# Output projection and first norm of three tiles issued during the mixer instead of after it, in a hybrid decoder layer

## The chip, the cores and the metric

One Trainium2 chip with 8 cores. Each core computes one sequence of the batch (BATCH = 8), and all cores run the same program. The metric is the device time of the slowest core in microseconds (us).

## The reference, cut to what matters

One layer (DEPTH = 1) on 16 meta tokens and 4096 real tokens of 1024 features; the outputs of the meta tokens are dropped.

```python
h = layer_norm(concat([meta, x]), ln_in_g, ln_in_b)
# mixer: one input projection of 2320 columns, two head groups, one output projection
proj = h @ w_in + b_in
q_s, k_s, v_s, q_g, k_g, v_g, r_g, g_lr = split(proj)
o_s = sliding_window_gqa(q_s, k_s, v_s, sinks)      # SWA: window 128, 8 heads on 2 kv heads
log_g = log_sigmoid(g_lr @ w_gate_lr2 + b_gate_lr2) / 16
o_g = chunked_gla(q_g, k_g, v_g, log_g)             # GLA: 4 heads with a running state
o_g = rms_norm(o_g, gla_norm_g) * silu(r_g)
mix = concat([o_s, o_g]) @ w_out
h = layer_norm(ALPHA * h + mix, ln1_g, ln1_b)
# FFN, 1024 -> 2816 -> 1024
h = layer_norm(ALPHA * h + (silu(h @ w_ffn_gate) * (h @ w_ffn_up)) @ w_ffn_down, ln2_g, ln2_b)
```

## The kernel before

A sequence is cut into 8 blocks of 512 tokens, a block into 4 tiles (j = 0 to 3) of 128 tokens. All instructions are written out by a Python program. Each engine has one queue and works through it in the order in which the program issued; waits on semaphores are derived from the buffers that an operation reads and writes. So the order in which the generators below are stepped is the order of every queue.

The parts for one block:

- `mixer_head(b)`: input norm and transposes of the four tiles (8 yields, 30 units), `m_qk` with Q, K, V of the attention (11 yields, 3.3 units), then `m_gla` and `m_swa`, which `merge` steps alternately. A yield carries an estimate of its cost, here called units. `m_gla` has 7 sections a tile with 13.2 units: V, G, K products (1.0), gate (3.0), decay with TRI1 (1.5), q and k products (2.5), scores A (0.7), output, state and norm (3.0), r gate and OGT (1.5). They are called g1 to g28 below, g1 to g7 for tile 0. `m_swa` has 2 sections for each of 2 kv heads a tile: scores with exponentials (3.0), then PV, division and OST (2.0); they are called s1 to s16. The order is g1, s1, g2, s2, ..., g16, s16, g17, ..., g28. They use the PSUM banks PB0 to PB3.
- `ffn(b)`: 44 steps on PB4 to PB7. 22 steps of gate and up products (16 matmuls each, then ScalarE's tanh and two VectorE operations through the one buffer SGF), then 22 steps of the down product (8 matmuls). The last addition of the halves to H is line 773.
- `post_f(b)`: 27 steps behind the FFN: loads x of tiles 0 and 1 of the next block again into XT0 and XT1 (which lie in AT, the FFN's activations), and takes the second norm of the four tiles of H and the input norm of the two x tiles through statistics, ScalarE's normalization (L798), VectorE's gain (L802) and GpSimd's bias (L805). Each H tile is then stored by a DMA that GpSimd issues.
- `tails(b)`: output projection of the four tiles (16 matmuls each, into all eight banks), addition of ALPHA times the input (L858: XT0, XT1 and, for tiles 2 and 3, the input norm's own buffers XS0 and XS1), norm of the four tiles, transposes (L421) into HT1, the FFN's input. The next FFN needs all four tiles of HT1.

`interleave` joins them: after each yield of the next block's mixer it issues FFN steps as long as nf/44 <= units/(F_FRAC x 126); once the FFN is issued, it takes 3 steps of `post_f` after each mixer yield. `tails` follows when all is issued. The prologue does the same for block 0 without an FFN, with one step of each extra generator (the weight conversions `casts`, `post_f`) after each mixer yield.

```python
while fl and nf / 44.0 <= nm / (F_FRAC * NM_UNITS):
    fl = step(gf); nf += 1
if not fl:
    for i, g in enumerate(extras):
        for _k in range(3 if gf is not None else 1):
```

Of the kernel before, what the change touches and what calls it, by code (L numbers as in the profile page):

```python
# [10 lines left out]
ALU = mybir.AluOpType  # L11
# [6 lines left out]
ALPHA = 2.0 ** 0.25  # L18
# [177 lines left out]
def _build(nblk, debug=False, stage=99):  # L196
# [25 lines left out]
    with ExitStack() as es:  # L222
# [86 lines left out]
        def bl(*names):  # L309
            return [B[n] for n in names]  # L310
# [46 lines left out]
        def casts_more():  # L357
            return iter(())

        def casts():  # L360
            for fc in range(NFC):
                for m, w in enumerate((w_fg, w_fu)):
                    P.dma("pool", wgu_s[fc, :, m, :, :], w[:, fc * 128:(fc + 1) * 128].rearrange("(k p) n -> p k n", p=128),
                          writes=bl(f"wgu_s{fc}"))
                yield 1
            for hf in range(2):
                for s in range(11):
                    P.dma("pool", wd_s[hf, s], w_fd[s * 256:(s + 1) * 256, hf * 512:(hf + 1) * 512]
                          .rearrange("(f p) n -> p f n", p=128), writes=bl(f"wd_s{hf}_{s}"))
                    yield 1  # L370
# [63 lines left out]
        def mm_group(e, out_ap, pairs):  # L434
            n = len(pairs)
            for idx, (l, r) in enumerate(pairs):
                i = e.matmul(out_ap, lhsT=l, rhs=r, start=(idx == 0), stop=(idx == n - 1))  # L437
            return i
# [69 lines left out]
        def merge(g1, g2):  # L508
# [3 lines left out]
            while live[0] or live[1]:  # L512
# [4 lines left out]
                        live[i] = False  # L517
                i ^= 1

        def mixer_head(b):  # L520
            def tick():
                return 1
            if b > 0:
                P.op("act", lambda e: e.activation(out=KST[0:64, :, 0:128], in_=KST[0:64, :, 512:640], func=AF.Copy),
                     reads=bl("KST3"), writes=bl("KSTp"))
                P.op("dve", lambda e: e.tensor_copy(out=VS[:, 0, :], in_=VS[:, 4, :]), reads=bl("VS3"), writes=bl("VSp"))
            for j in range(4):
                T = 4 * b + j
                xs, xb = ln_in_tile(T)
                if debug:  # L530
                    P.dma("pool", dbg_h0[T * 128:(T + 1) * 128, :], xs[:, :], reads=xb)
                yield 6.0
                transpose_tile(xs, xb, HT0, bl(f"HT0_{j}"), j, (0, 1))
                yield 1.5
            yield from m_qk(b)
            yield from merge(m_gla(b), m_swa(b))
            if debug:
                P.dma("pool", dbg_o[b, :, 0:4, :], OST[:], reads=bl(*[f"OST{j}" for j in range(4)]))
                P.dma("pool", dbg_o[b, :, 4:8, :], OGT[:], reads=bl(*[f"OGT{j}" for j in range(4)]))

        def m_gla(b):
            def tick():
                return 1
            for j in range(4):
# [104 lines left out]
                for hh in range(4):  # L649
                    P.op("dve", lambda e, hh=hh, tc=tc: e.scalar_tensor_tensor(  # L650
                        out=OGT[:, hh, tc], in0=PB[3][:, hh * 128:(hh + 1) * 128], scalar=BCOL[:, 18 + hh:19 + hh],
                        in1=SGM[:, hh * 128:(hh + 1) * 128], op0=ALU.add, op1=ALU.mult),
                        reads=bl("PB3", "BCOL", "GB"), writes=bl(f"OGT{j}"))
                yield 1.5
        def m_qk(b):
            def mvs(e):
# [26 lines left out]
        def m_swa(b):  # L683
            def tick():
                return 1
            for j in range(4):
                T = 4 * b + j
                tc = slice(j * 128, (j + 1) * 128)
                for k in range(2):
# [27 lines left out]
                    def mpv(e, k=k, j=j, T=T, ptc=ptc, ptp=ptp):  # L717
# [18 lines left out]
                        out=OST[:, 2 * k:2 * k + 2, tc], in0=PB[3][:, 0:256].rearrange("p (a q) -> p a q", a=2),  # L736
                        in1=RDEN[:, 0:256].rearrange("p (a q) -> p a q", a=2), op=ALU.mult),
                        reads=bl("PB3", "RDEN"), writes=bl(f"OST{j}"))
                    yield 2.0

        def ffn(b):
# [67 lines left out]
        def post_f(b):  # L809
            items = []  # L810
            if b >= 0:
                for j in range(4):
                    items.append((H[:, j, :], bl(f"H{j}"), 4, j))
            if b + 1 < nblk:
                for j in range(2):
                    T = 4 * (b + 1) + j
                    P.dma("sp", XT[j], x[T * 128:(T + 1) * 128, :], writes=XTB[j])
                    items.append((XT[j], XTB[j], 0, None))
            yield 1
            stats = []  # L820
            for (t, tb, gi, j) in items:
                stats.append(ln_a(t, tb))
                yield 1
            for (L, lb) in stats:
                ln_b(L, lb)
            yield 1
            for (L, lb) in stats:
                ln_c(L, lb)
            yield 1
            for (t, tb, gi, j), (L, lb) in zip(items, stats):  # L830
                ln_n(t, tb, L, lb)
                yield 1
            for (t, tb, gi, j) in items:
                ln_g(t, tb, gi)
                yield 1
            for (t, tb, gi, j) in items:
                ln_bias(t, tb, gi)
                if j is not None:
                    T = 4 * b + j
                    P.dma("pool", out[T * 128:(T + 1) * 128, :], H[:, j, :], reads=bl(f"H{j}"))  # L840
                yield 1

        def tails(b):
            XA = [(XT[0], XTB[0]), (XT[1], XTB[1]), (XS[0][:, :], bl("XS0")), (XS[1][:, :], bl("XS1"))]
            for j in range(4):
                tc = slice(j * 128, (j + 1) * 128)
                for hf in range(2):
                    cs = slice(hf * 512, (hf + 1) * 512)
                    pbi = 2 * j + hf
                    P.op("pe", lambda e, tc=tc, cs=cs, pbi=pbi: mm_group(e, PB[pbi][:, :],  # L850
                         [((OST[:, kk, tc] if kk < 4 else OGT[:, kk - 4, tc]), W_OUT[:, kk, cs]) for kk in range(8)]),
                         reads=bl(f"OST{j}", f"OGT{j}", "W_OUT"), writes=bl(f"PB{pbi}"))
            for j in range(4):
                xs, xb = XA[j]
                for hf in range(2):
                    cs = slice(hf * 512, (hf + 1) * 512)
                    pbi = 2 * j + hf
                    P.op("dve", lambda e, j=j, cs=cs, pbi=pbi, xs=xs: e.scalar_tensor_tensor(  # L858
                        out=H[:, j, cs], in0=xs[:, cs], scalar=ALPHA, in1=PB[pbi][:, :], op0=ALU.mult, op1=ALU.add),
                        reads=xb + bl(f"PB{pbi}"), writes=bl(f"H{j}"))  # L860
            items = [(H[:, j, :], bl(f"H{j}"), 2) for j in range(4)]
            stats = [ln_a(t, tb) for (t, tb, gi) in items]
            for (L, lb) in stats:
                ln_b(L, lb)
            for (L, lb) in stats:
                ln_c(L, lb)
            for (t, tb, gi), (L, lb) in zip(items, stats):
                ln_n(t, tb, L, lb)
            for (t, tb, gi) in items:
                ln_g(t, tb, gi)  # L870
            for (t, tb, gi) in items:
                ln_bias(t, tb, gi)
            for j in range(4):
                T = 4 * (b + 1) + j
                if debug:
                    P.dma("pool", dbg_h1[T * 128:(T + 1) * 128, :], H[:, j, :], reads=bl(f"H{j}"))
                transpose_tile(H[:, j, :], bl(f"H{j}"), HT1, bl(f"HT1_{j}"), j, (2 * j, 2 * j + 1))
# [3 lines left out]
                pass  # L881

        NM_UNITS = 126.0
        F_FRAC = 0.75

        def step(g):
            try:
# [5 lines left out]
        def interleave(gm, gf, extras):  # L893
            nm = nf = 0
            fl = gf is not None
            el = [True] * len(extras)
            if gm is not None:
                for w in gm:
                    nm += float(w)
                    while fl and nf / 44.0 <= nm / (F_FRAC * NM_UNITS):  # L900
                        fl = step(gf)
                        nf += 1
# [3 lines that stand above are left out]
                                if el[i]:  # L906
                                    el[i] = step(g)
            while fl:
                fl = step(gf)
            for i, g in enumerate(extras):  # L910
                while el[i]:
                    el[i] = step(g)

        interleave(mixer_head(0), None, [casts(), casts_more(), post_f(-1)])
        tails(-1)
        ckpt(2)
        for b in range(nblk):
            gm = mixer_head(b + 1) if b + 1 < nblk else None
            interleave(gm, ffn(b), [post_f(b)])
            if b + 1 < nblk:  # L920
                tails(b)
        print("sbuf bytes remaining", nc.sbuf_bytes_remaining)
        P.finish()
        P.emit()
# [26 lines left out]
```

How the kernel before makes its waits and increments, by code:

```python
                def f(e):  # L126
                    for waits, fn, inc in self.q[name]:
                        for t in waits:
                            e.wait_ge(t.sem, t.val)
                        if fn is not None:
                            ins = fn(e)
                            ins.then_inc(inc[0], inc[1])
```

## Time and profile before

| | |
|---|---|
| median of 3 runs | 3261.6 us (3259.23 to 3271.1) |
| profiled execution | 3269.97 us, span of its slowest core 3268.3 us |
| TensorE (PE) busy | 2213.0 us, 68% of the span |
| VectorE (DVE) busy | 1227.2 us, 38% |
| ScalarE (ACT) busy | 886.5 us, 27% |
| GpSimd (POOL) busy | 511.0 us, 16% |
| chain that ended last | PE 52%, DVE 16%, issue 10%, ACT 9%, DMA 8%, POOL 3% |

The chain is followed back from the last instruction: at each step to what released it. Shares of the whole span are averages over stages that repeat eight times, so the rows below take one block's period apart.

### The profile page before, as it was taken

The page shows a single profiled execution, that of the slowest core. Times are in us where ns is not written, and L with a number is a line of the kernel's source. Part 1 is how long each engine was busy: PE and PEld are TensorE (multiplying, and loading weights), DVE is VectorE, ACT ScalarE, POOL GpSimd, SP SyncE. Part 2 cuts the span into 40 slices and gives each one's busy share as a digit, 9 for nine tenths or more (in the row PEclk, how much of TensorE's full clock was granted, in tenths as well). Part 3 has the DMA queues.
Part 4 walks back from the last instruction along what each step waited for, and adds up shares of the span by engine and source line. Part 5 has one row for each costly group of instructions (what it writes and reads, how often), then busy time and mean ns, then how long its engine had stood idle before and what let it go on. Part 6 is the DMA issues. An engine that isn't in the chain of part 4 may idle for free.

```text
span 3268.3 us, 35788 instructions; the slowest of 8 cores (3240.0 to 3268.3 us)
## 1 busy us (share of the span) xinstructions
PE 2213.0 (68%) x11766; PEld 1131.2 (35%) x11766; DVE 1227.2 (38%) x1944; ACT 886.5 (27%) x1574; POOL 511.0 (16%) x345
## 2 busy tenths in 40 slices
PE   0130667886589856886589856886588756985595
PEld 0020343343344333443344333442344333442331
DVE  0120325235442255335442355325442345335432
ACT  0020223322232233322232233322332233323211
POOL 0033302012110122012110122012110122012101
PEclk9965668997699868987699868987699868997797
DMA  7067602221031102211031102211031102211032
GB/s 133 26 74 68 82 3 84 74 65 49 26 117 62 55 27 84 75 62 52 26 116 61 56 26 84 79 61 55 20 116 62 55 26 97 76 57 62 1 139 87
DMA packets 120548, 210.86 MB, mean 65 GB/s; under 512 B 55944, under 2 KB 62105, under 8 KB 120367
## 3 DMA queue, kind: packets, MB, share of 16 engines
q1 hardware_dynamic: 61938, 167.64, 15.2%
q0 software_dynamic: 58432, 40.93, 7.8%
q8 instruction: 101, 1.65, 0.2%
q14 instruction: 77, 0.63, 0.1%
HBM read 215.91 MB, written 34.08 MB: 76 GB/s over the span
## 4 chain that ended last, share of the span: by engine, by line
PE 52%; DVE 16%; issue 10%; ACT 9%; DMA 8%; POOL 3%; DVEq 1%; ACTq 0%; SPq 0%; POOLq 0%
PE PB L437 29%; PE PB L766 10%; DMA wgu_s<-w_ffn_gate 3%; PE PB L629 2%; DVE LST L783 2%; POOL H L805 2%; DVE LST L782 2%; DMA BCOL<-b_in 1%; DVE AT L802 1%; PE PB L569 1%; ACT GB L644 1%; DVE OGT L650 1%; DVE SGF L752 1%; PE PB L452 1%; PE PB L730 1%
## 5 line engine op out<-in xcount | busy, mean ns | idle before, releaser
L437 PE MATMUL PB<-HT,WGU 128*128 128x512 bf16 x2816 | 661.4, 392 | 74.1 <-DVE SGF L752 43.3
L437 PEld LDWEIGHTS PB<-HT,WGU 128*128 128x128 bf16 x2816 | 275.2, 100 | 438.8 <-issue 156.4
L437 PE MATMUL PB<-HT,W_IN 128*64 128x128 bf16 (+3 forms) x3776 | 393.9, 276 | 21.6 <-DVE OST L735 20.3
L766 PE MATMUL PB<-WD,AT 128*128 128x512 bf16 x1408 | 376.7, 416 | 23.9 <-DVE H L773 14.7
L437 PEld LDWEIGHTS PB<-HT,W_IN 128*64 128x64 bf16 (+2 forms) x3776 | 305.2, 123 | 132.4 <-issue 59.9
L805 POOL TENSOR_TENSOR H<-H,LNC 128x1024 f32<-128x1024 f32 x64 | 179.7, 2823 | 829.1 <-DVE H L802 828.6
L703 POOL TENSOR_TENSOR PT<-PT,MCUR 128x512 bf16<-128x512 bf16 x64 | 74.3, 1161 | 1244.2 <-ACT PT L702 1244.2
L752 DVE SCALAR_TENSOR_TENSOR SGF<-SGF,PB 128x512 f32<-128x512 f32 x176 | 121.1, 688 | 368.8 <-ACT SGF L751 366.4
L766 PEld LDWEIGHTS PB<-WD,AT 128*128 128x128 bf16 x1408 | 137.1, 105 | 236.2 <-issue 125.5
L734 DVE RECIPROCAL RDEN<-PB 128x256 f32<-128x256 f32 x64 | 112.5, 1758 | 262.7 <-PE PB L730 262.7
L751 ACT ACTIVATE SGF<-PB 128x512 f32<-128x512 f32 x176 | 105.1, 597 | 315.5 <-PE PB L437 193.0
L421 PE MATMUL PB<-IDENT,H 128*128 128x128 f32 x256 | 60.8, 417 | 152.4 <-POOL H L805 150.8
L400 POOL TENSOR_TENSOR XS<-XS,LNC 128x1024 f32<-128x1024 f32 (+1 forms) x33 | 77.6, 2352 | 539.2 <-DVE XS L398 539.2
L437 PE MATMUL PB<-W_IN,HT 128*128 128x128 bf16 (+2 forms) x768 | 127.2, 326 | 49.3 <-DVE OGT L650 32.6
L802 DVE TENSOR_TENSOR H<-H,LNC 128x1024 f32<-128x1024 f32 x64 | 131.6, 2109 | 19.9 <-ACT H L798 19.9
L702 ACT ACTIVATE PT<-PB 128x512 bf16<-128x512 f32 x64 | 38.2, 597 | 360.1 <-PE PB L693 357.3
L754 DVE SCALAR_TENSOR_TENSOR AT<-SGF,PB 128x512 bf16<-128x512 f32 x176 | 121.1, 688 | 38.6 <-PE PB L437 23.3
L720 PE MATMUL PB<-PT,VS 128*64 128x256 bf16 x128 | 41.4, 323 | 124.5 <-POOL PT L703 74.5
L629 PE MATMUL PB<-SQ,ONESF 128*128 128x512 f32 x64 | 62.8, 1083 | 85.9 <-ACT SQ L628 85.9
L452 PE MATMUL PB<-GB,TRI 128*128 128x256 f32 (+1 forms) x66 | 34.5, 620 | 122.1 <-ACT GB L450 122.1
L627 ACT ACTIVATE SBF<-S 64x512 bf16<-64x512 f32 x32 | 20.1, 629 | 330.2 <-DVE S L625 330.2
L421 PEld LDWEIGHTS PB<-IDENT,H 128*128 128x128 f32 x256 | 49.7, 221 | 165.0 <-issue 165.0
(145 smaller groups left out, 2738.6 us busy)
## 6 DMA issues: line engine op xcount, KB each, us to landing
WGU<-wgu_s SPq DMA_DIRECT2D x176, 512.0 KB, 3.3
WD<-wd_s SPq DMA_DIRECT2D x176, 256.0 KB, 2.6
XS<-x SPq DMA_DIRECT2D x32, 512.0 KB, 4.5
out<-H POOLq DMA_DIRECT2D x32, 512.0 KB, 2.9
AT<-x SPq DMA_DIRECT2D x16, 512.0 KB, 5.0
wgu_s<-w_ffn_gate POOLq DMA_DIRECT2D x22, 256.0 KB, 5.5
wgu_s<-w_ffn_up POOLq DMA_DIRECT2D x22, 256.0 KB, 4.9
wd_s<-w_ffn_down POOLq DMA_DIRECT2D x22, 256.0 KB, 9.3
```

What stands on the lines that cost most here:

```text
L400: P.op("pool", lambda e: e.tensor_tensor(out=dst, in0=dst, in1=LNC[0:np_, gi + 1, :], op=ALU.add), reads=wb + bl("LNC"), writes=wb)
L421: i = e.transpose(out=PB[pb][:, k * 128:(k + 1) * 128], in_=src[:, kk * 128:(kk + 1) * 128], identity=IDENT[:])
L437: i = e.matmul(out_ap, lhsT=l, rhs=r, start=(idx == 0), stop=(idx == n - 1))
L629: P.op("pe", lambda e: e.matmul(PB[0][:, :], lhsT=ONESF[:, :], rhs=SQ[:, :], start=True, stop=True), reads=bl("SQ", "CONST"), writes=bl("P ...
L703: P.op("pool", lambda e: e.tensor_tensor(out=PT[:, 0, :].rearrange("p (g q) -> p g q", g=4), in0=PT[:, 0, :].rearrange("p (g q) -> p g q", ...
L734: P.op("dve", lambda e: e.reciprocal(out=RDEN[:, 0:256], in_=PB[3][:, 256:512]), reads=bl("PB3"), writes=bl("RDEN"))
L751: P.op("act", lambda e, pg=pg: e.activation(out=SGF[:], in_=PB[pg][:, :], func=AF.Tanh, scale=0.5), reads=bl(f"PB{pg}"), writes=bl("SGF"))
L752: P.op("dve", lambda e, pg=pg: e.scalar_tensor_tensor(out=SGF[:], in0=SGF[:], scalar=1.0, in1=PB[pg][:, :], op0=ALU.add, op1=ALU.mult), re ...
L754: P.op("dve", lambda e, fc=fc, pu=pu: e.scalar_tensor_tensor(out=AT[:, fc, :], in0=SGF[:], scalar=0.5, in1=PB[pu][:, :], op0=ALU.mult, op1 ...
L766: i = e.matmul(PB[4 + j][:, :], lhsT=AT[:, fc, j * 128:(j + 1) * 128], rhs=WD[wb][:, sub, :], start=(fc == 0), stop=(fc == NFC - 1))
L802: P.op("dve", lambda e: e.tensor_tensor(out=t, in0=t, in1=LNC[:, gi, :], op=ALU.mult), reads=tb + bl("LNC"), writes=tb)
L805: P.op("pool", lambda e: e.tensor_tensor(out=t, in0=t, in1=LNC[:, gi + 1, :], op=ALU.add), reads=tb + bl("LNC"), writes=tb)
```

## The change

`tails_early(b)` is a generator that stands behind `post_f(b)` in the extras (`chain`). For tiles 0, 1 and 2 in turn it waits until the mixer has issued both OGT and OST of the tile (`prog`), and then issues the tile's tail in six steps, on PB4 and PB5 or PB6 and PB7. `tails` does what is left, tile 3. F_FRAC goes from 0.75 to 0.6. The prologue gets `tails_early` too.

```diff
+        prog = {"gla": 0, "swa": 0, "next": 0}
+
         def mixer_head(b):
+            prog["gla"] = prog["swa"] = 0
...
+                prog["gla"] = j + 1
...
+                    if k == 1:
+                        prog["swa"] = j + 1
...
+        def tails_early(b):
...
+            prog["next"] = 0
+            while prog["next"] < 3:
+                j = prog["next"]
+                if min(prog["gla"], prog["swa"]) <= j:
+                    yield 0
+                    continue
...
+                pbs = (4, 5) if j % 2 == 0 else (6, 7)
+                for hf in range(2):
+                    cs = slice(hf * 512, (hf + 1) * 512)
+                    pbi = pbs[hf]
+                    P.op("pe", lambda e, tc=tc, cs=cs, pbi=pbi: mm_group(e, PB[pbi][:, :],
...
+                    yield 0
+                    P.op("dve", lambda e, j=j, cs=cs, pbi=pbi, xs=xs: e.scalar_tensor_tensor(
...
+                t, tb = H[:, j, :], bl(f"H{j}")
+                L, lb = ln_a(t, tb)
+                yield 0
+                ln_b(L, lb)
+                ln_n(t, tb, L, lb)
+                yield 0
+                ln_g(t, tb, 2)
+                ln_bias(t, tb, 2)
+                yield 0
...
+                transpose_tile(H[:, j, :], bl(f"H{j}"), HT1, bl(f"HT1_{j}"), j, pbs)
+                prog["next"] = j + 1
+                yield 0
...
-        def tails(b):
+        def tails(b, start=0):
...
-            for j in range(4):
+            for j in range(start, 4):
...
-        F_FRAC = 0.75
+        F_FRAC = 0.6
...
-        interleave(mixer_head(0), None, [casts(), casts_more(), post_f(-1)])
-        tails(-1)
+        interleave(mixer_head(0), None, [casts(), chain(post_f(-1), tails_early(-1))])
+        tails(-1, prog["next"])
...
-            gm = mixer_head(b + 1) if b + 1 < nblk else None
-            interleave(gm, ffn(b), [post_f(b)])
             if b + 1 < nblk:
-                tails(b)
+                interleave(mixer_head(b + 1), ffn(b), [chain(post_f(b), tails_early(b))])
+                tails(b, prog["next"])
+            else:
+                interleave(None, ffn(b), [post_f(b)])
```

## Rows read from the trace of the kernel before

**Rows 1.** The cores: span and mean granted clock of the slowest.
```profile
core 2: 3268.3 us, clock 0.823
```
**Rows 2.** The chain that ended last, in order of time: start, us, what.
```profile
600.69 29.18 PE PB L437 x160
...
1602.35 8.81 PE PB L437 x40
...
2799.23 29.18 PE PB L437 x160
```
**Rows 3.** Stretches of one period: length, then busy time by engine, clock, DMA.
```profile
1268.60:1336.20 67.60, 57.62 (x257) 26.18 (x258) 33.22 (x52) 27.49 (x41) 9.41 (x4) 0.92 0.37 130
...
1365.20:1468.00 102.80, 87.51 (x439) 40.09 (x436) 29.30 (x48) 26.83 (x47) 11.36 (x10) 0.88 0.20 62
1468.00:1503.20 35.20, 31.85 (x205) 15.73 (x204) 9.31 (x16) 7.07 (x12) 4.54 (x4) 0.90 0.22 75
1503.20:1561.50 58.30, 26.58 (x138) 14.56 (x139) 42.73 (x58) 17.96 (x39) 19.49 (x12) 0.62 0.09 37
1561.50:1596.30 34.80, 22.45 (x176) 16.90 (x175) 9.31 (x22) 9.92 (x18) 0.00 (x0) 0.70 0.00 0
...
1610.30:1638.90 28.60, 8.38 (x37) 6.44 (x36) 19.34 (x27) 11.19 (x22) 12.10 (x4) 0.58 0.13 50
```
**Rows 4.** Timeline of VectorE, end of the FFN: start, us, instruction.
```profile
1507.09 2.47 DVE L773 SCALAR_TENSOR_TENSOR H<-H,PB 128x512 f32<-128x512 f32 x4
```
**Rows 5.** Timeline of TensorE, end of the FFN; in brackets the idle before, releaser.
```profile
1468.01 1.90 PE L766 MATMUL PB<-WD,AT 128*128 128x512 bf16 x8
...
1501.27 1.89 PE L766 MATMUL PB<-WD,AT 128*128 128x512 bf16 x8
1507.32 0.27 PE L720 MATMUL PB<-PT,VS 128*64 128x256 bf16 x1 [4.16 <-DVE OGT L650]
...
1510.81 4.49 PE L437 MATMUL PB<-W_IN,HT 128*128 128x512 bf16 x16
```
**Rows 6.** Timeline of TensorE, last GLA tile, tails and start of the FFN.
```profile
1570.99 1.03 PE L437 MATMUL PB<-W_IN,HT 128*128 128x256 bf16 x8 [3.90 <-DVE OGT L650]
...
1627.04 1.94 PE L421 MATMUL PB<-IDENT,H 128*128 128x128 f32 x8 [15.89 <-POOL H L805]
...
1635.93 1.68 PE L421 MATMUL PB<-IDENT,H 128*128 128x128 f32 x8 [0.37 <-POOL H L805]
1638.86 7.07 PE L437 MATMUL PB<-HT,WGU 128*128 128x512 bf16 x32 [1.26 <-DVE VS L526]
```
**Rows 7.** Timeline of VectorE in the tails: last addition, statistics of two tiles.
```profile
1611.32 0.69 DVE L858 SCALAR_TENSOR_TENSOR H<-XS,PB 128x512 f32<-128x512 f32 x1 [1.04 <-PE PB L437]
1611.93 0.69 DVE L782 BATCH_NORM_STATS2 LST<-H 128x6 f32<-128x512 f32 x1
...
1613.90 0.68 DVE L782 BATCH_NORM_STATS2 LST<-H 128x6 f32<-128x512 f32 x1
```
**Rows 8.** Timeline of ScalarE in the tails: table load and normalization.
```profile
1614.06 1.28 ACT L790 ACT_TABLE_LOAD   x1 [14.48 <-DVE LST L785]
...
1620.78 4.62 ACT L798 ACTIVATE H<-H,LST 128x1024 f32<-128x1024 f32 x4
```
**Rows 9.** Instructions of three lines: count, then ns min/median/max, first and last start.
```profile
L802 DVE TENSOR_TENSOR H<-H,LNC x64: 1212/1416/3652, 517.3 to 3252.6; 128x1024 f32<-128x1024 f32 x64
...
L805 POOL TENSOR_TENSOR H<-H,LNC x64: 2349/3196/3341, 518.6 to 3259.9; 128x1024 f32<-128x1024 f32 x64
...
L623 DVE TENSOR_TENSOR S<-S,EBL x32: 673/674/4802, 346.7 to 3046.5; 64x512 f32<-64x512 f32 x32
```
**Rows 10.** Timeline of TensorE in the prologue: starts of g11, g15 and g21.
```profile
390.57 5.73 PE L437 MATMUL PB<-HT,W_IN 128*64 128x128 bf16 x64
...
426.73 3.82 PE L437 MATMUL PB<-W_IN,HT 128*128 128x512 bf16 x16
...
456.06 3.62 PE L437 MATMUL PB<-HT,W_IN 128*128 128x128 bf16 x32
```

More of the change, by code:

```diff
@@ L841, in post_f @@
                 yield 1
-        def tails(b):
+        def tails_early(b):
             XA = [(XT[0], XTB[0]), (XT[1], XTB[1]), (XS[0][:, :], bl("XS0")), (XS[1][:, :], bl("XS1"))]
-            for j in range(4):
+            prog["next"] = 0
[4 more added lines that the diff above has]
+                    continue
+                tc = slice(j * 128, (j + 1) * 128)
+                xs, xb = XA[j]
+                pbs = (4, 5) if j % 2 == 0 else (6, 7)
[3 more added lines that the diff above has]
+                    P.op("pe", lambda e, tc=tc, cs=cs, pbi=pbi: mm_group(e, PB[pbi][:, :],
+                         [((OST[:, kk, tc] if kk < 4 else OGT[:, kk - 4, tc]), W_OUT[:, kk, cs]) for kk in range(8)]),
+                         reads=bl(f"OST{j}", f"OGT{j}", "W_OUT"), writes=bl(f"PB{pbi}"))
+                    yield 0
+                    P.op("dve", lambda e, j=j, cs=cs, pbi=pbi, xs=xs: e.scalar_tensor_tensor(
+                        out=H[:, j, cs], in0=xs[:, cs], scalar=ALPHA, in1=PB[pbi][:, :], op0=ALU.mult, op1=ALU.add),
+                        reads=xb + bl(f"PB{pbi}"), writes=bl(f"H{j}"))
+                t, tb = H[:, j, :], bl(f"H{j}")
[7 more added lines that the diff above has]
+                yield 0
+                T = 4 * (b + 1) + j
+                if debug:
+                    P.dma("pool", dbg_h1[T * 128:(T + 1) * 128, :], H[:, j, :], reads=bl(f"H{j}"))
+                transpose_tile(H[:, j, :], bl(f"H{j}"), HT1, bl(f"HT1_{j}"), j, pbs)
+                prog["next"] = j + 1
+                yield 0
+        def tails(b, start=0):
+            XA = [(XT[0], XTB[0]), (XT[1], XTB[1]), (XS[0][:, :], bl("XS0")), (XS[1][:, :], bl("XS1"))]
+            for j in range(start, 4):
                 tc = slice(j * 128, (j + 1) * 128)
@@ L852, in tails @@
                          reads=bl(f"OST{j}", f"OGT{j}", "W_OUT"), writes=bl(f"PB{pbi}"))
-            for j in range(4):
+            for j in range(start, 4):
                 xs, xb = XA[j]
@@ L860, in tails @@
                         reads=xb + bl(f"PB{pbi}"), writes=bl(f"H{j}"))
-            items = [(H[:, j, :], bl(f"H{j}"), 2) for j in range(4)]
+            items = [(H[:, j, :], bl(f"H{j}"), 2) for j in range(start, 4)]
             stats = [ln_a(t, tb) for (t, tb, gi) in items]
@@ L872, in tails @@
                 ln_bias(t, tb, gi)
-            for j in range(4):
+            for j in range(start, 4):
                 T = 4 * (b + 1) + j
@@ L912, in interleave, with chain @@
                     el[i] = step(g)
-        interleave(mixer_head(0), None, [casts(), casts_more(), post_f(-1)])
-        tails(-1)
+        def chain(*gens):
+            for g in gens:
+                yield from g
+        interleave(mixer_head(0), None, [casts(), chain(post_f(-1), tails_early(-1))])
+        tails(-1, prog["next"])
         ckpt(2)
         for b in range(nblk):
-            gm = mixer_head(b + 1) if b + 1 < nblk else None
-            interleave(gm, ffn(b), [post_f(b)])
             if b + 1 < nblk:
-                tails(b)
+                interleave(mixer_head(b + 1), ffn(b), [chain(post_f(b), tails_early(b))])
+                tails(b, prog["next"])
+            else:
+                interleave(None, ffn(b), [post_f(b)])
         print("sbuf bytes remaining", nc.sbuf_bytes_remaining)
```

## The prediction

> **What bounds the kernel now.** I read the cores first: the profiled core is the slowest one and runs at a mean granted clock of 0.823 [rows 1]. The profiled execution took 3269.97 us, 8.4 above the median of 3261.6; I work out differences in the trace and put them on the median.
>
> The chain of waits shows a pattern: the run of 160 matmuls of the Q and K projections comes 7 times, from 600.69 to 2799.23 [rows 2], so one period is (2799.23 - 600.69)/6 = 366.4 us. The change acts on 7 such periods and once in the prologue, so 1 us per period is 7 us, and 0.5% (16 us, about what a measurement can tell from no change) is 2.3 us per period.
>
> The stretches of one period [rows 3] show three kinds of time. From 1268.6 to 1503.2 the FFN fills TensorE: it is busy 57.6 of 67.6, 87.5 of 102.8 and 31.9 of 35.2 us. From 1503.2 to 1596.3 the mixer runs without the FFN and TensorE is busy 26.6 of 58.3 and 22.5 of 34.8 us, at 0.62 and 0.70 of the clock. From 1596.3 to 1638.9 the tails run: the output projection first, and then from 1610.3 TensorE does 8.4 us of work in 28.6. That last stretch is what the change attacks.
>
> **Which step lands where.** A mixer pass adds up to 30 (input norm) + 3.3 (Q, K, V) + 52.8 (GLA) + 40 (SWA) = 126.1 units. The 44th FFN step is issued once the units reach 43/44 of F_FRAC x 126: 92.3 before, 73.9 after. Counting GLA and SWA sections alternately from 33.3, that is at g14 (92.7) before and g10 (75.0) after. The trace bears out the count: the last FFN additions (L773) start on VectorE at 1507.09 [rows 4], right where g14's last OGT operation releases the PV matmuls of s14 at 1507.32 [rows 5]. After the change post_f's 27 steps go, three a section, into s10 to s14; tile 0's six steps follow in g15 and s15, tile 1's in g16 and s16; tile 2 waits for g21 and takes g21 and g22; tile 3 stays in tails. So three tiles do get their tails early.
>
> The grain matters. In s15 the three steps are: small ScalarE operations and normalization; VectorE gain and GpSimd bias; transposes. No mixer section stands between the start of the norm's application and the transposes, and the transposes stand in TensorE's queue ahead of the gate matmul of g16. TensorE keeps its order: at 1507.32 it had waited 4.16 us for OGT with the PV matmuls at its head, while the g15 matmuls behind them, whose first half needs only HT0 and PB2, ran at 1510.81 [rows 5]. By the Trainium skill ("TensorE: Matmul & The Clock Gate", Part 2, step-by-step) only weight loads are pulled ahead and matmuls stay in program order; the trace agrees. If matmuls could pass, the three early tails would cost TensorE's work alone, the first rival below.
>
> **One tile's tail, serial.** 40 output-projection matmuls take 8.81 [rows 2], so a tile's 16 take 3.5 at the upper clock. Behind them: addition 0.69 [rows 7] and a gap, 0.75; four statistics operations, 2.0 (1611.93 to the next tile's at 1613.9); table load 1.28 [rows 8] and three small ScalarE operations, 2.4 with gaps; normalization 4.62/4 = 1.16, with its gap 1.25; gain 1.21 at least [rows 9], 1.3 with its gap; bias 2.35, 2.4 with its gap; 0.4 to the transposes. Sum 10.5. The eight transposes take 1.94 (1627.04) at the lower clock [rows 6].
>
> The gain: from tile 3's first output-projection matmuls to the next FFN there were 1638.86 - 1602.35 = 36.5 us. One tile alone takes 3.5 + 10.5 + (1638.86 - 1635.93 =) 2.9 = 16.9. Gain **19.6**.
>
> The cost is what each early tail holds TensorE up. The projection runs at about the clock that this stretch has: 3.5/0.62 = 5.6 for tiles 0 and 1, 3.5/0.70 = 5.0 for tile 2.
> - Tile 0: 5.6 + 10.5 + 1.9, less 1.0 (s15's scores run inside, an estimate from the 3.5 of twelve PV matmuls), less 1.3 (the table load moves here from g16): 15.7.
> - Tile 1: 5.6 + 9.2 (no load) + 1.9, less 3.5 of s16's PV (1507.32 to 1510.81 [rows 5]): 13.2.
> - Tile 2: 5.0 + 10.5 + 1.9, less 1.3 for the load, less 1.1 for the second half of g22's matmuls, which stood behind OGT before too [rows 6]: 15.0.
>
> Sum **44**. With the projection wholly at the upper clock it is 38; wholly at the lower, 49. Queued behind the waiting transposes are the gate (g16), the TRI1 product (g17) and the gate (g23), and behind each of these the whole GLA chain, which has no other cover there. Early tails minus gain: **+24.4** per period.
>
> **The moved FFN.** Four more gate/up steps fall into the input-norm stage (18 instead of 14), at 7.07/2 = 3.54 each [rows 6]: 14.2. From g1 to s10 there are 2 gate/up and 22 down steps instead of 6 and 13; with a down step at 1.90 [rows 5] that is 48.9 instead of 45.9. Together 17 us of TensorE. The two stretches have 10.0 and 15.3 us idle [rows 3], so the bounds are 0 and +17. Idle there is mostly waits for SGF, which more steps of the same kind don't all fill: +10.
>
> From g11 on, the nine down steps are gone (1468.01 the first, 1501.27 the last [rows 5]; 9 x 1.9 = 17 us of work). What uncovered sections take the prologue shows: g11 to g15 36.2 (390.57 to 426.73), g15 to mrg of tile 2 29.3 (to 456.06) [rows 10]. Before, g15 to that mrg took 1561.5 - 1510.8 = 50.7, so post_f costs 21.4 there. Moved to s10 to s14 it costs the same again if nothing changes: 36.2 + 21.4 + 29.3 = 86.9 instead of 93.5 - 1.8 = 91.7, a gain of 4.8. Following the queues section by section, post_f's six gains now stand ahead of g14's OGT operations, but statistics and normalizations fall beside waits on PV and S32: a gain of 12. I take -9; bounds 0 and -14. The moved FFN nets **+1** (-14 to +17 with the extremes together).
>
> SP's queue: the x loads of post_f are issued after the last WD load as before, and the next XS0 load, which waited for tile 2's addition, comes earlier; nothing waits for it longer. POOL: post_f's six biases take 14 to 20 us (2.35 to 3.34 each [rows 9]) and their four output transfers stand between them; tile 0's first addition, which needs XT0's bias, comes by the walk about 25 us after the first bias starts. If that cover is short, VectorE waits, and all behind it; I leave this out of the sum.
>
> **Prologue.** There one extra step goes into each section, so six sections lie over each tail. I count the projection at the lower clock (7), the transposes 1.9 and about 1 us of wait each, 3 x 10 - 19.6 = **+10**, bounds -10 and +25.
>
> **Sum.** 7 x (24.4 + 1) + 10 = 188. 3261.6 + 188 = **3450** (3458 for the profiled execution).
>
> **Rivals.** *The early tails are hidden (faster).* For: TensorE stands idle 31.7 us between 1503.2 and 1561.5 [rows 3], and VectorE is busy 42.7 of the 58.3. If the mixer would be waiting anyway, a tail costs only 5.4 us of matmuls (3.5 + 1.9): 16.2 - 19.6 = -3.4, and with the moved FFN at -2 instead of +1, -5.4 a period; with the prologue at 0 that is 3224. It decides once the three together hold TensorE for less than 19.6, 6.5 each. Against: VectorE's load there is post_f, which has moved on by g15, and the mixer's next instruction stands behind the transposes. 0.08.
>
> *It cancels (same).* The moved FFN at its lower bound, -14, and the projection near the upper clock (38 - 19.6 = +18): +4 a period, and with the prologue at its -10 that is 28 - 10 = 18: 3280, at the edge of no change. 0.05.
>
> *VectorE and GpSimd hold each other up.* L623 takes 0.674 in the median and 4.80 at most [rows 9]. If each early bias held such an operation for 4.1, that is 3 x 4.1 x 7 = 86 more: 3536. Against: in s15, s16 and g22 no VectorE operation with both inputs in SBUF is queued at that place. 0.04. The Trainium skill ("SBUF — State Buffer", "SBUF: two separate sides") makes this an exclusive lock against a GpSimd operation that reads SBUF; the rows agree.
>
> **Chances.** My forecast, slower because three tails stand serially in TensorE's order, 0.83. Its own range: tails +18 to +29, moved FFN -8 to +8, so about +10 to +35 a period, 3335 to 3515. Left out of that are the first two rivals (0.13), the third (0.04) and the forecast's edges (0.03): 0.2 together, so it stands as the range. Slower by over 0.5% is forecast and third rival: 0.87; within it 0.05; faster 0.08.
>
> **What would show it.** In the new profile the idle before the transposes (L421 of H, releaser POOL L805) comes four times a period, at 8 to 10 us for three of them within the mixer; from tile 3's projection to the next FFN there are 17 us instead of 36.5; the input-norm stage grows by about 10 us, and the stretch without FFN to some 180 us at a clock of 0.6. I am wrong if transposes wait under 3 us each, if the input-norm stage doesn't grow, or if g11 to s14 take over 60 us because XT0's bias comes late.

## The result

The changed kernel takes 3500.8 us (median) against 3261.6 of the kernel before in the same series, 239 us more; the ratio is 1.0733, 95% interval 1.071 to 1.0756. The prediction was 3450, 3335 to 3515, slower. These medians and all comparisons below leave out the executions in which one die ran at a lower granted clock.

Line numbers move with the change: the gain L802 is L808 in the changed kernel, the bias L805 is L811, L623 is L626, L647 is L650 and the OGT operation L650 is L653.

The profile after first, the page's busy times of the slowest core (profiled execution, 3502.2 us):

```profile
span 3500.7 us, 35628 instructions; the slowest of 8 cores (3473.8 to 3500.7 us)
...
PE 2235.8 (64%) x11603; PEld 1141.1 (33%) x11766; DVE 1205.0 (34%) x1944; ACT 873.3 (25%) x1560; POOL 500.9 (14%) x345
```

The engines are busy about as long as before; the span is 232 us longer than that of the kernel before's profiled execution, so what came is waiting. The chain's QK run (47 matmuls, with the FFN step beside it) gives the period: (3028.39 - 645.20)/6 = 397.2 us, 30.8 more than before.

```profile
645.20 9.69 PE PB L437 x47
...
3028.39 9.69 PE PB L437 x47
```

The stretches of one period: the first two shown are cut where [rows 3] are cut, the third begins with g11 and ends with s14, and the rest are cut at the r gate of tile 2, the gate of tile 3, its r gate and the next FFN (length; busy time of PE, PEld, DVE, ACT, POOL; granted clock, DMA share, GB/s):

```profile
1341.60:1421.10 79.50, 70.66 (x314) 32.23 (x321) 38.21 (x59) 29.87 (x45) 9.40 (x4) 0.95 0.37 133
...
1450.40:1550.20 99.80, 85.71 (x438) 38.66 (x444) 25.83 (x44) 21.86 (x41) 11.34 (x10) 0.91 0.19 61
1550.20:1609.60 59.40, 22.60 (x145) 12.02 (x146) 44.22 (x52) 18.85 (x39) 22.01 (x14) 0.60 0.09 36
1609.60:1667.00 57.40, 32.47 (x172) 19.18 (x174) 20.21 (x35) 11.31 (x22) 6.94 (x4) 0.68 0.00 0
1667.00:1695.50 28.50, 13.69 (x72) 8.54 (x71) 8.33 (x16) 7.80 (x13) 2.34 (x1) 0.68 0.15 55
1695.50:1715.60 20.10, 12.97 (x96) 8.89 (x96) 5.32 (x13) 3.42 (x8) 0.00 (x0) 0.67 0.01 2
1715.60:1744.40 28.80, 10.74 (x56) 6.85 (x56) 8.02 (x16) 8.10 (x14) 2.34 (x1) 0.68 0.00 0
```

The input-norm stage grew from 67.6 to 79.5, the stage from g1 to s10 fell from 102.8 to 99.8. From the end of s10's PV to the next FFN it takes 194.2 us, now without any FFN step; before it was 1638.9 - 1468.0 = 170.9, with nine down steps in the first 35.2. The four waits on GpSimd's bias that answer to the one of 15.89 in [rows 6] are in TensorE's timeline (brackets: idle before, releaser):

```profile
1613.90 1.03 PE L437 MATMUL PB<-W_OUT,OST 128*128 128x512 bf16 x4
...
1628.31 1.94 PE L421 MATMUL PB<-IDENT,H 128*128 128x128 f32 x8 [10.04 <-POOL H L811]
1630.18 1.22 PE L446 MATMUL PB<-WG,GLR 32*128 32x256 f32 x2
...
1648.46 1.94 PE L421 MATMUL PB<-IDENT,H 128*128 128x128 f32 x8 [7.31 <-POOL H L811]
1650.33 1.97 PE L572 MATMUL PB<-TRI,GB 128*64 128x128 f32 x8
...
1667.05 3.62 PE L437 MATMUL PB<-HT,W_IN 128*128 128x128 bf16 x32
1676.94 1.49 PE L437 MATMUL PB<-W_OUT,OST 128*128 128x512 bf16 x3 [6.27 <-DVE OGT L653]
...
1693.68 1.94 PE L421 MATMUL PB<-IDENT,H 128*128 128x128 f32 x8 [8.54 <-POOL H L811]
1695.55 1.22 PE L446 MATMUL PB<-WG,GLR 32*128 32x256 f32 x2
...
1715.58 3.56 PE L437 MATMUL PB<-HT,W_IN 128*128 128x128 bf16 x32
1725.40 1.49 PE L437 MATMUL PB<-W_OUT,OST 128*128 128x512 bf16 x3 [6.27 <-DVE OGT L653]
...
1741.47 1.94 PE L421 MATMUL PB<-IDENT,H 128*128 128x128 f32 x8 [10.80 <-POOL H L811]
1744.42 9.64 PE L437 MATMUL PB<-HT,WGU 128*128 128x512 bf16 x31 [1.01 <-DVE VS L529]
```

The gate (1630.18), the TRI1 product (1650.33) and the gate of the last tile (1695.55) each start right behind the transposes that waited 10.04, 7.31 and 8.54 us. Over the run the transposes of H have 32 such waits, 273.3 us in all, against 150.8 in the kernel before.

A second thing stands on VectorE and GpSimd between g13 and g14. VectorE's timeline, then GpSimd's:

```profile
1580.52 10.99 DVE L808 TENSOR_TENSOR H<-H,LNC 128x1024 f32<-128x1024 f32 x4
1591.43 7.20 DVE L808 TENSOR_TENSOR AT<-AT,LNC 128x1024 f32<-128x1024 f32 x2
1598.56 5.40 DVE L650 SCALAR_TENSOR_TENSOR GB<-GB,SQ 128x512 f32<-128x512 f32 x1
1604.06 1.71 DVE L653 SCALAR_TENSOR_TENSOR OGT<-PB,BCOL,GB 128x128 bf16<-128x128 f32 x4
```
```profile
1598.75 4.64 POOL L811 TENSOR_TENSOR AT<-AT,LNC 128x1024 f32<-128x1024 f32 x2
```

post_f's six gains take 18.2 us (six at the 1.21 of [rows 9] would be 7.3; in the kernel before they took 14.5), and L650, 0.69 elsewhere, takes 5.40 while GpSimd works through two biases. s14's PV matmuls behind them, at 1605.92, waited 20.53 us instead of the 4.16 of [rows 5]. That is not all loss, since post_f stood behind these matmuls before. Of the signs named in the prediction, a late bias of XT0 did not show: the biases end at 1603.39, and tile 0's first addition runs at 1615.97, released by its projection. But g11 to s14 took 59.4, close to the 60 named for it, with these long gains in it.

### The profile page after: what moved, and what is told of

Same layout as the page of the kernel before. It is cut to its first block, busy times and chain, and to the rows that moved or that the text cites. A ratio compares the mean times of both kernels' runs of the same rounds, so it can differ in the third digit from the quotient of the medians.

```text
span 3500.7 us, 35628 instructions; the slowest of 8 cores (3473.8 to 3500.7 us)
## 1 busy us (share of the span) xinstructions
PE 2235.8 (64%) x11603; PEld 1141.1 (33%) x11766; DVE 1205.0 (34%) x1944; ACT 873.3 (25%) x1560; POOL 500.9 (14%) x345
## 4 chain that ended last, share of the span: by engine, by line
PE 51%; DVE 16%; ACT 10%; issue 8%; DMA 8%; POOL 4%; another core or an unknown queue 2%; DVEq 0%; ACTq 0%; SPq 0%; POOLq 0%
PE PB L437 31%; PE PB L772 8%; DMA wgu_s<-w_ffn_gate 4%; DVE H L808 3%; POOL H L811 2%; PE PB L421 2%; PE PB L632 2%; DVE LST L789 2%; ACT H L804 2%; DVE LST L788 1%; DMA BCOL<-b_in 1%; DVE AT L808 1%; PE PB L572 1%; DMA WGU<-wgu_s 1%
## 5 line engine op out<-in xcount | busy, mean ns | idle before, releaser
L437 PE MATMUL PB<-HT,WGU 128*128 128x512 bf16 x2746 | 645.1, 391 | 81.4 <-DVE SGF L758 39.2
L772 PE MATMUL PB<-WD,AT 128*128 128x512 bf16 x1348 | 362.2, 411 | 17.9 <-DVE H L779 2.7
L811 POOL TENSOR_TENSOR H<-H,LNC 128x1024 f32<-128x1024 f32 x64 | 158.2, 2471 | 1035.4 <-DVE H L808 1034.8
L421 PE MATMUL PB<-IDENT,H 128*128 128x128 f32 x256 | 62.1, 423 | 273.3 <-POOL H L811 273.3
L437 PE MATMUL PB<-W_OUT,OST 128*128 128x512 bf16 x231 | 86.5, 507 | 113.2 <-DVE OGT L653 113.2
L808 DVE TENSOR_TENSOR H<-H,LNC 128x1024 f32<-128x1024 f32 x64 | 111.5, 1772 | 76.4 <-ACT H L804 76.4
L437 PE MATMUL PB<-W_IN,HT 128*128 128x128 bf16 (+2 forms) x760 | 116.0, 312 | 3.5 <-PE PB L734 2.3
L431 DVE CAST HT<-PB 128x512 bf16<-128x512 f32 x64 | 44.2, 690 | 192.9 <-PE PB L421 151.6
```

Of the source, the lines that this page charges most:

```text
L421: i = e.transpose(out=PB[pb][:, k * 128:(k + 1) * 128], in_=src[:, kk * 128:(kk + 1) * 128], identity=IDENT[:])
L772: i = e.matmul(PB[4 + j][:, :], lhsT=AT[:, fc, j * 128:(j + 1) * 128], rhs=WD[wb][:, sub, :], start=(fc == 0), stop=(fc == NFC - 1))
L808: P.op("dve", lambda e: e.tensor_tensor(out=t, in0=t, in1=LNC[:, gi, :], op=ALU.mult), reads=tb + bl("LNC"), writes=tb)
L811: P.op("pool", lambda e: e.tensor_tensor(out=t, in0=t, in1=LNC[:, gi + 1, :], op=ALU.add), reads=tb + bl("LNC"), writes=tb)
```

## The experiments

Two suspects: the transposes waiting at the head of TensorE's queue, or the moved FFN with post_f's new place. The first four runs tell them apart.

**F_FRAC alone**, in the kernel before.

```diff
-        F_FRAC = 0.75
+        F_FRAC = 0.6
```

> The kernel before with F_FRAC 0.6 alone: no early tails. Theory (what costs is the three transposes waiting at the head of TensorE's queue): the moved FFN costs what the two traces leave for it, +9 us a period up to s10 and -5.5 from there to tile 2's r gate, so +3.5 a period, some 25 us: ratio to before 1.004 to 1.012. Rival (the moved FFN and post_f's new place are the main cost): +20 us a period or more, ratio 1.045 or more.

Measured: ratio 1.0051 (1.0031 to 1.0071), 17 us, 2.4 us a period if all of it is put on the seven periods. The moved FFN alone is not the cause. s14's PV waits there too, for the same OGT:

```profile
1524.52 0.39 PE L720 MATMUL PB<-PT,VS 128*64 128x256 bf16 x1 [15.97 <-DVE OGT L650]
```

**Early tails alone.** The changed kernel with `F_FRAC = 0.75`.

> The changed kernel with F_FRAC back at 0.75: early tails alone. post_f ends in g20 again, so tiles 0, 1 and 2 take g21 to g26. Theory: each still holds TensorE, about 17 + 15 + 14 us, less 17 gained at the end, +29 a period and +12 in the prologue: ratio to before 1.06 to 1.075. Rival (the moved FFN is the main cost): ratio under 1.02.

Measured: 1.0515 (1.0485 to 1.0544). Not the moved FFN, but less than I expected. In the period shown the three tails cost 38 us, not 46: from the r gate of tile 2 to that of tile 3 it takes 1682.50 - 1613.04 = 69.5 us, before 31.4 (lines below). The end gains 18.9: from tile 3's r gate to the next FFN 27.1 us instead of 46.0. That is +19 here; the mean of the seven periods, (3268.39 - 548.26)/7 = 388.6 from first FFN to last against (3099.79 - 534.26)/7 = 366.5, is +22. Tile 0's projection now falls into the wait for OGT of tile 2, which stood idle before. TensorE's timeline, first the r gates of tiles 2 and 3 in the kernel before, then this run:

```profile
1561.48 3.62 PE L437 MATMUL PB<-HT,W_IN 128*128 128x128 bf16 x32
...
1592.91 3.54 PE L437 MATMUL PB<-HT,W_IN 128*128 128x128 bf16 x32
```
```profile
1613.04 2.98 PE L437 MATMUL PB<-HT,W_IN 128*128 128x128 bf16 x32
1616.08 0.81 PE L437 MATMUL PB<-W_OUT,OST 128*128 128x512 bf16 x3
...
1633.08 1.94 PE L421 MATMUL PB<-IDENT,H 128*128 128x128 f32 x8 [10.14 <-POOL H L811]
...
1653.56 1.94 PE L421 MATMUL PB<-IDENT,H 128*128 128x128 f32 x8 [8.49 <-POOL H L811]
...
1674.22 1.94 PE L421 MATMUL PB<-IDENT,H 128*128 128x128 f32 x8 [9.19 <-POOL H L811]
...
1682.50 2.41 PE L437 MATMUL PB<-HT,W_IN 128*128 128x128 bf16 x32
...
1709.59 9.32 PE L437 MATMUL PB<-HT,WGU 128*128 128x512 bf16 x31 [1.01 <-DVE VS L529]
```

So the two parts don't add: F_FRAC 0.6 costs 0.5% without early tails and about 2% with them.

**Transposes deferred.** The changed kernel; the early tiles' transposes leave `tails_early` and are issued by `tails`, behind tile 3's projection and statistics.

```diff
-                transpose_tile(H[:, j, :], bl(f"H{j}"), HT1, bl(f"HT1_{j}"), j, pbs)
                 prog["next"] = j + 1
...
             stats = [ln_a(t, tb) for (t, tb, gi) in items]
+            for j in range(start):
+                transpose_tile(H[:, j, :], bl(f"H{j}"), HT1, bl(f"HT1_{j}"), j, (2 * j, 2 * j + 1))
```

> The changed kernel, F_FRAC 0.6, with the transposes of tiles 0 to 2 issued in the tails (behind tile 3's projection) instead of right after their norms. Theory: the waits of 7 to 10 us before the transposes go; a tile early costs its projection, 3.5 to 5.4, and 1 to 3 of ScalarE and VectorE order: 3 x 6 - 17 + 3.5, about +4.5 a period, ratio to before 1.00 to 1.02. Rival (the moved FFN, or the early norms' place in ScalarE's and VectorE's queues, is the cost): ratio 1.05 or more.

Measured: 1.0134 (1.011 to 1.0159). Moving nothing but these transposes takes 6 of the 7.3% away. Of the 32 waits on a bias before transposes of H 8 are left in its trace, one for each pass of the mixer (tile 3's). The wait in TensorE's order is the main cause.

**post_f's biases on VectorE.**

```diff
             for (t, tb, gi, j) in items:
-                ln_bias(t, tb, gi)
+                P.op("dve", lambda e, t=t, gi=gi: e.tensor_tensor(out=t, in0=t, in1=LNC[:, gi + 1, :], op=ALU.add),
+                     reads=tb + bl("LNC"), writes=tb)
```

> The changed kernel with post_f's six biases on VectorE instead of GpSimd. Theory (GpSimd's biases hold VectorE's operations with two inputs in SBUF): post_f's six gains fall from 18.2 to about 7.3 us, g14's L650 from 5.4 to 0.7, six biases of 1.2 come to VectorE: 8 to 12 us a period less, ratio to before 1.047 to 1.058. Rival (the gains are long for another reason): six biases more on VectorE's queue, ratio 1.08 or more.

Measured: 1.0431 (1.0399 to 1.0464), 3% of the time before or 99 us less, more than expected: six additions more on VectorE make the kernel faster. A period is 11.3 us shorter by the traces, within the 8 to 12 expected ((3252.57 - 549.86)/7 = 386.1 from first FFN to last against (3328.18 - 546.18)/7 = 397.4); the expectation left out the last block, whose post_f has no mixer beside it (8.6 us less from the last FFN's start to the end). Per line, ns min/median/max:

```profile
L808 DVE TENSOR_TENSOR AT<-AT,LNC x16: 1211/1212/1216, 221.9 to 3110.0; 128x1024 f32<-128x1024 f32 x16
...
L650 DVE SCALAR_TENSOR_TENSOR GB<-GB,SQ x32: 679/692/694, 364.9 to 3230.5; 128x512 f32<-128x512 f32 x32
```

No x tile's gain takes 3.64 any more, and no L650 5.40.

**Is there a gain in the idea?** The deferred transposes with F_FRAC 0.75, where post_f ends in g20 and the early tiles start at g21:

> F_FRAC 0.75, early projection and norm of tiles 0 to 2 from g21 on, their transposes deferred to the tails. Theory: with the transposes out of the way the tiles cost their projection and some ScalarE and VectorE order (4 to 6 us each) against 17 gained, and the moved FFN is taken back: ratio to before 0.995 to 1.01. Rival (the early norms are free once no transpose waits): 17 us a period gained, ratio 0.975 or less.

Measured: 0.9999 (0.9984 to 1.0014). No difference, with three tiles' projections and norms moved. TensorE's timeline (r gate of tile 2; part of an early tile's projection; scores of A and the products behind the mask; r gate of tile 3; transposes; FFN), the scores and products in the kernel before, then VectorE's in g26 and g27:

```profile
1557.03 3.62 PE L437 MATMUL PB<-HT,W_IN 128*128 128x128 bf16 x32
...
1575.56 1.91 PE L437 MATMUL PB<-W_OUT,OST 128*128 128x512 bf16 x4
...
1589.22 0.38 PE L606 MATMUL PB<-QTT,KTT 64*128 64x128 bf16 x4 [2.44 <-DVE KTT L600]
1596.21 0.27 PE L615 MATMUL PB<-AM,VG 128*128 128x128 bf16 x1 [6.61 <-DVE AM L609]
...
1602.71 3.04 PE L437 MATMUL PB<-HT,W_IN 128*128 128x128 bf16 x32
...
1616.85 2.78 PE L421 MATMUL PB<-IDENT,H 128*128 128x128 f32 x24
1627.81 1.94 PE L421 MATMUL PB<-IDENT,H 128*128 128x128 f32 x8 [8.17 <-POOL H L811]
1631.01 1.01 PE L437 MATMUL PB<-HT,WGU 128*128 128x512 bf16 x2 [1.27 <-DVE VS L529]
```
```profile
1584.88 0.38 PE L603 MATMUL PB<-QTT,KTT 64*128 64x128 bf16 x4 [2.43 <-DVE KTT L597]
1586.42 0.27 PE L612 MATMUL PB<-AM,VG 128*128 128x128 bf16 x1 [1.16 <-DVE AM L606]
```
```profile
1594.03 1.22 DVE L808 TENSOR_TENSOR H<-H,LNC 128x1024 f32<-128x1024 f32 x1 [2.41 <-ACT H L804]
1595.17 0.68 DVE L609 TENSOR_TENSOR AM<-PB,MASKU 128x512 bf16<-128x512 f32 x1
1595.77 2.51 DVE L626 TENSOR_TENSOR S<-S,EBL 64x512 f32<-64x512 f32 x1
```

From tile 3's r gate to the FFN it takes 28.3 us instead of 46.0 (1592.9 to 1638.9): 17.7 gained. But from tile 2's r gate to tile 3's it takes 45.7 (1557.03 to 1602.71) instead of 31.4: 14.3 lost. Of these 8.8 come before the scores of A (32.2 instead of 23.4 from the r gate), where the projections of the early tiles stand between the mixer's matmuls. The other 5.5 come at the mask of A (L609): it stands behind tile 2's gain, which waits for ScalarE's normalization, and the wait before the products is 6.61 instead of 1.16. (L626 beside a bias takes 2.51 instead of 0.67; nothing waits for it here.) What was late in the tails is now late in the mixer, through matmuls that nothing hides and through VectorE's and ScalarE's order. The 3.4 us that stay gained in this period are set off by the prologue, where the first FFN starts at 545.21 instead of 534.26; early tails without the prologue's were not run.

**The two together, and the second cause alone.**

> The same with post_f's six biases on VectorE. Theory (a GpSimd bias and a VectorE operation with two inputs in SBUF hold each other up wherever post_f stands): gains 14.5 to 7.3 us, L626 4.8 to 0.7, biases 7.3 more on VectorE: 4 to 8 us a period less than with GpSimd, ratio to before 0.98 to 1.00. Rival (it mattered in the changed kernel only because the gains stood ahead of g14's OGT): no difference to the run without.

Measured: 0.9833 (0.9813 to 0.9852).

> The kernel before with post_f's six biases on VectorE, nothing else. Theory: 4 to 8 us a period less, ratio 0.983 to 0.993. Rival: 0.997 to 1.01.

Measured: 0.982 (0.9806 to 0.9835), just below the range expected; L623 takes 0.676 at most there, not the 4.80 of [rows 9]. The kernel before gains as much without early tails as with them (1.8% against 1.7%), and no run with early tails beats 0.982.

> The changed kernel with both: transposes of the early tiles deferred, post_f's biases on VectorE, F_FRAC 0.6. If the two causes add, ratio to before about 1.013 - 0.030 = 0.983 (0.978 to 0.99). If one hides the other, 1.00 or more.

Measured: 0.9864 (0.9846 to 0.9881): within the intervals of the runs the two causes of the changed kernel's loss add.

**The tails' biases too.** In the kernel before, post_f as in the run above, and in `tails`:

```diff
             for (t, tb, gi) in items:
                 ln_g(t, tb, gi)
-            for (t, tb, gi) in items:
-                ln_bias(t, tb, gi)
+                P.op("dve", lambda e, t=t, gi=gi: e.tensor_tensor(out=t, in0=t, in1=LNC[:, gi + 1, :], op=ALU.add),
+                     reads=tb + bl("LNC"), writes=tb)
```

> The kernel before with post_f's biases and the tails' four biases on VectorE, each right behind its gain. The tails' gain and bias took 13.5 us from the first gain to the last bias; on VectorE alone 8 x 1.21 = 9.7: 3.8 us a period less than with post_f's biases moved alone (0.982), ratio to before 0.972 to 0.977. Rival (GpSimd's share of the tails was hidden): no difference to 0.982.

Measured: 0.9722 (0.9709 to 0.9736), 3179.46 us in the profiled execution: faster than both kernels. Gains on VectorE and biases on GpSimd in the tails of the kernel before, then four gains and four biases on one engine, VectorE's timeline, first and last:

```profile
1622.10 8.95 DVE L802 TENSOR_TENSOR H<-H,LNC 128x1024 f32<-128x1024 f32 x4 [2.21 <-ACT H L798]
1623.47 12.10 POOL L805 TENSOR_TENSOR H<-H,LNC 128x1024 f32<-128x1024 f32 x4 [66.75 <-DVE H L802]
```
```profile
1574.97 1.22 DVE L802 TENSOR_TENSOR H<-H,LNC 128x1024 f32<-128x1024 f32 x1 [2.21 <-ACT H L798]
1576.30 1.23 DVE L872 TENSOR_TENSOR H<-H,LNC 128x1024 f32<-128x1024 f32 x1
...
1583.69 1.23 DVE L872 TENSOR_TENSOR H<-H,LNC 128x1024 f32<-128x1024 f32 x1
```

They end 9.95 us after the first gain starts, against 13.5 when two engines shared them.

**One early tile.** The changed kernel with `while prog["next"] < 1`.

> The changed kernel with tile 0 alone early (F_FRAC 0.6). Theory (each early tile is paid singly, by its hold of TensorE): tile 0 costs about 16 us a period, the tails lose 5 to 6 by one tile less, the moved FFN 2 to 3: +12 to 14 a period, ratio to before 1.024 to 1.034. Rival (most of the loss comes with the first early tile, through the queues that it upsets): 1.05 or more.

Measured: 1.0325 (1.0279 to 1.0371). One tile of the three costs less than half of the 7.3%: the loss grows with the tiles, it doesn't come with the first.

## Why the prediction was right

The mechanism was the one forecast: each early tile's transposes wait for its norm at the head of TensorE's queue, and the mixer stands behind them. Deferring only the transposes shows it. The size came out low, 188 us against 239, and the time lies near the upper edge of the range. The terms of the sum, from the stretch shown (402.8 against 370.3 us):

- Gain at the end, 19.6 forecast: from tile 3's r gate to the FFN 1744.42 - 1715.58 = 28.8 instead of 46.0, **17.1**. The tile's projection, alone and behind an idle stretch of 6.27, took 5.3 us (1725.40 to 1730.67) at a granted clock of 0.68 in this stretch, not 3.5. (The matmuls at 1602.35 [rows 2], which the prediction calls tile 3's first, are the second half of tile 1's projection: it writes PB3, which the last OGT operation reads. The 36.5 counts from the end of that operation, where one tile alone can start too, so the figure stands.)
- Tiles 0 and 1, 15.7 + 13.2 forecast: g15 to the r gate of tile 2 took 1667.05 - 1609.95 = 57.1; without tails the prologue's 29.3 [rows 10]: **27.8**, against 28.9. Only the two together are measured.
- Tile 2, 15.0 forecast: from the r gate to the gate 28.5 instead of 10.5, less 0.9 for the table load moved: **17.1**. The first half of g22's matmuls, which had run while OGT was awaited, now stands behind the projection; I hadn't counted it.
- Moved FFN, +1 forecast: 11.9 - 3.0 = +8.9 ahead of s10 (forecast 10); from there to the r gate 1667.05 - 1550.2 - 27.8 = 89.1 instead of 93.5, -4.4 (forecast -9): **+4.5**. This is the term most mis-sized. With my own row-based figure, -4.8 instead of -9, it would have been +5; I went half way to a walk through the queues that gave 12, and the walk left out that post_f's gains on VectorE and biases on GpSimd run against each other just where g14's OGT stands behind them. How this term and that of tiles 0 and 1 share their 32.3 rests on the 29.3: F_FRAC 0.6 alone has 31.4 in that place (1528.15 to 1559.50), and by it they are 25.7 and 6.6.
- Prologue, +10 forecast: the first FFN starts at 546.18 instead of 534.26, **+11.9**.

Together 27.8 + 17.1 - 17.1 + 4.5 = +32.3 a period here against +25.4, and with the prologue 7 x 32.3 + 11.9 = 238 against 188; by the mean periods, 7 x 30.8 + 11.9 = 228. The two profiled executions differ by 232, the medians by 239.

Of the rivals, the hidden tails fell: the transposes wait 7 to 11 us each. "It cancels" fell as a forecast, though the deferred variant at F_FRAC 0.75 does cancel. The third, VectorE and GpSimd holding each other up, was real, but in another place: not at the early tails' biases (2.34 each, with no VectorE operation of two inputs beside them) but at post_f's. There I had given it no price, and taking it out is worth 3% in the changed kernel and 1.8% in the kernel before. With post_f's biases on VectorE in both kernels the ratios to before are 1.0431 and 0.982, so there the change costs their difference, 0.061 or some 200 us: nearer to the 188 forecast than to the 239 measured with them on GpSimd.

The Trainium skill ("SBUF — State Buffer", "Who interferes with whom") says that a VectorE instruction with two inputs in SBUF contends with a GpSimd instruction that reads SBUF; these runs agree (18.2 us for six gains beside GpSimd, 1.21 each without it).

Left open: why F_FRAC 0.6 costs four times as much with early tails as alone. The stretches place most of it in the tails themselves: at F_FRAC 0.75 they cost 38 us and the end gains 18.9, in the changed kernel 27.8 + 17.1 = 44.9 (42.8 with the other base) and 17.1. Tile 0's projection being hidden in g21 is one part seen; the rest was not tried.

## What to carry to other kernels

Work moved forward into another chain's gaps is paid wherever an in-order queue meets an unfinished input: issue an early tail's last, dependent step (here the transposes) only where its input is surely ready, and count what stands behind it on every engine. Getting rid of one such wait is not yet a gain; with the transposes deferred and F_FRAC at 0.75 the loss went, but the same projections and norms then delayed the mixer, on TensorE, VectorE and ScalarE, by most of what the end had won. Before moving work, look for operations whose duration has two values, as [rows 9] had: here splitting a norm's gain and bias over VectorE and GpSimd was slower than VectorE doing both.

## What the runs showed of the hardware that I had not expected

L650 starts by the profile 0.19 us before the first of two GpSimd biases (1598.56 and 1598.75), takes 5.40 us and ends 0.57 after the second: by these times it was held through both, though they are two instructions (with the biases on VectorE it takes 0.694 at most). In the tails, four gains and four biases of 1.22 on VectorE alone end sooner (9.95 us) than shared with GpSimd (13.5 us).
